# Layer 1: sorted scores transposed one unit later, index scores three per unit, keys rotated apart from queries, prompt scores on 64 rows

### What does this kernel compute?

```python
q, k, v, qi, ki, wi = jnp.split(x @ w_in, offs, axis=-1)   # widths 1024, 256, 256, 512, 64, 8
q = _rope(q.reshape(b, n, 16, 64), pos, 16)
k = _rope(k.reshape(b, n, 4, 64), pos, 16)
qi = _rope(qi.reshape(b, n, 8, 64), pos, 32)
ki = _rope(ki.reshape(b, n, 1, 64), pos, 32)[:, :, 0]
...
dots = jnp.einsum('bqhd,bkd->bqhk', bqi, ki).astype(F32)
score = jnp.einsum('bqh,bqhk->bqk', bwi.astype(F32) * idx_scale, jax.nn.relu(dots))
score = jnp.where(mask[None], score, -jnp.inf)
_, idx = lax.top_k(score, n_sel)            # 64 of 256 for prompts, 256 of 1032 for samples
...
s = jnp.einsum('bqhgd,bqkhd->bqhgk', bq, ks).astype(F32) * (HD_B ** -0.5)
p = jax.nn.softmax(jnp.where(valid[:, :, None, None, :], s, -jnp.inf), axis=-1)
o = jnp.einsum('bqhgk,bqkhd->bqhgd', p, vs)
```

### What does the change do?

The sorted scores are transposed at the fifth chunk of unit 13, and reversed at its eighth, in place of unit 12. The prompt index scores go inside and behind units 10 to 12, three to a unit. GpSimd rotates the keys of a tile by themselves when their unit is copied out, and the queries later, those of tile 1 in two halves; the load of cached keys that waited for the whole rotation now waits for the last half. In layer 1's batches the two heads of a prompt score use 64 rows each of one unpadded query tile and write two banks; zeroing that tile and the padded copy fall away. The samples' values move to another bank. In batch 0 the wait for the selection stands before the first prompt score.

```diff
@@ SyncE: loads of cached keys and values
                             if item((what, pr))[0] == item(("b_in", 4))[0] + SLOTS:
-                                sp.wait_ge(*at("rotated1", 3))
+                                sp.wait_ge(*at("queries_rotated", 4))
@@ GpSimd
-            def keys_and_queries(t):
-                rotate(t, 0, HB + KVB, 8, "cosA", "sinA")
+            def keys(t):
+                rotate(t, OFF_K, KVB, 8, "cosA", "sinA")
                 if t < 2:
...
                 pool.sem_inc(S("rotated1"), 1)
                 store_keys(t)
+
+            def queries(t, first, heads):
+                rotate(t, first * HD, heads, 8, "cosA", "sinA")
+                pool.sem_inc(S("queries_rotated"), 1)
...
-                keys_and_queries(2)
+                queries(2, 0, HB)
+                keys(2)
...
-                for u in range(4):
+                for u in range(3):
+                    add_index_scores(u)
+                pool.wait_ge(*at("qkv_evac1", 10))
+                keys(0)
+                for u in range(3, 6):
                     add_index_scores(u)
                 pool.wait_ge(*at("qkv_evac1", 12))
-                keys_and_queries(0)
-                for u in range(4, 8):
+                queries(0, 0, HB)
+                for u in range(6, 8):
                     add_index_scores(u)
-                pool.wait_ge(*at("qkv_evac1", 15))
-                keys_and_queries(1)
-                pool.memset(QZ, 0.0).then_inc(S("pq1_zero"), 1)
+                pool.wait_ge(*at("qkv_evac1", 13))
+                keys(1)
+                for j in range(2):
+                    pool.wait_ge(*at("qkv_evac1", 14 + j))
+                    queries(1, HB // 2 * j, HB // 2)
@@ TensorE
+                    if layer == 1 and m % 4 == 0:
+                        pe.wait_ge(*at("queries_rotated", 3 + m // 4))
...
                     for c in range(2):
-                        if layer == 0:
-
-                            if qt == 0 and c == 0:
-                                pe.wait_ge(*at("o0_evac", m + 1))
-                                pe.wait_ge(*at("qchunk", m * 2 + 2))
-                            rows = slice(64 * c, 64 * c + 64)
-                            ins = pe.matmul(PS[:, 6 + c, 256:256 + kw], QZ[rows, 0, 128 * qt:128 * qt + 128],
-                                            QZ[rows, 1, 0:kw], start=True, stop=True)
-                        else:
-                            ins = pe.matmul(PS[:, 7, c * 256:c * 256 + kw], QZ[:, c, 128 * qt:128 * qt + 128],
-                                            KT[:, m // 2, 0:kw], start=True, stop=True)
+                        rows = slice(64 * c, 64 * c + 64)
+                        keys = QZ[rows, 1, 0:kw] if layer == 0 else KT[rows, m // 2, 0:kw]
+                        ins = pe.matmul(PS[:, 6 + c, 256:256 + kw], QZ[rows, 0, 128 * qt:128 * qt + 128], keys,
+                                        start=True, stop=True)
...
                 for k in range(KD):
-                    if k == 6:
-                        between()
+                    if k in between:
+                        between[k]()
...
-            for n in range(10, 14):
-                if n == 12:
-                    unit(n, sorted_turn)
-                    sorted_reverse()
-                else:
-                    unit(n)
-                for u in range(2 * (n - 10), 2 * (n - 10) + 2):
-                    prompt_index_scores(u)
+            index_scores = [functools.partial(prompt_index_scores, u) for u in range(8)]
+            unit(10, {3: index_scores[0], 6: index_scores[1]})
+            index_scores[2]()
+            unit(11, {3: index_scores[3], 6: index_scores[4]})
+            index_scores[5]()
+            unit(12, {3: index_scores[6], 6: index_scores[7]})
+            unit(13, {4: sorted_turn, 7: sorted_reverse})
             unit(14)
...
                 keys_turn(b, 0)
+                if b == 0:
+                    pe.wait_ge(*at("selection", 1))
                 scores0()
                 keys_turn(b, 1)
                 scores1()
-                if b == 0:
-                    pe.wait_ge(*at("selection", 1))
...
@@ ScalarE: the copy of a prompt query
-                    if layer == 0:
-                        copy(QZ[:, 0, :], PS[:, 7, 0:256], "pq0_evac")
-                        return
-                    for c in range(2):
-                        copy(QZ[64 * c:64 * c + 64, c, :], PS[64 * c:64 * c + 64, 7, 0:256],
-                             f"pq{layer}_evac" if c else None)
+                    copy(QZ[:, 0, :], PS[:, 7, 0:256], f"pq{layer}_evac")
```

More of the change, by code:

```diff
@@ L144 @@
     "qkv_mm#": 18, "qkv_evac#": 18, "turn#_mm": 28, "turn#_evac": 28, "rotated#": 3, "out_mm#": 6, "out_evac#": 6,
-    "ple_mm#": 6, "experts_used#": 3 * NE + 1, "pq#_mm": 8, "pq#_evac": 8, "pq#_zero": 0, "ps#_mm": 16, "pmask#": 16,
+    "ple_mm#": 6, "experts_used#": 3 * NE + 1, "pq#_mm": 8, "pq#_evac": 8, "ps#_mm": 16, "pmask#": 16,
     "pmax#": 16, "pexp#": 16, "pw#": 16, "pat#_mm": 16, "pat#_evac": 16, "po#_mm": 16, "po#": 16,
@@ L749, in scores @@
                     kw = 128 * (qt + 1)
+                    if layer == 0 and qt == 0:
+                        pe.wait_ge(*at("o0_evac", m + 1))
+                        pe.wait_ge(*at("qchunk", m * 2 + 2))
                     for c in range(2):
-                        if layer == 0:
-                            if qt == 0 and c == 0:
-                                pe.wait_ge(*at("o0_evac", m + 1))
-                                pe.wait_ge(*at("qchunk", m * 2 + 2))
-                            rows = slice(64 * c, 64 * c + 64)
-                            ins = pe.matmul(PS[:, 6 + c, 256:256 + kw], QZ[rows, 0, 128 * qt:128 * qt + 128],
-                                            QZ[rows, 1, 0:kw], start=True, stop=True)
-                        else:
-                            ins = pe.matmul(PS[:, 7, c * 256:c * 256 + kw], QZ[:, c, 128 * qt:128 * qt + 128],
-                                            KT[:, m // 2, 0:kw], start=True, stop=True)
+                        rows = slice(64 * c, 64 * c + 64)
+                        keys = QZ[rows, 1, 0:kw] if layer == 0 else KT[rows, m // 2, 0:kw]
+                        ins = pe.matmul(PS[:, 6 + c, 256:256 + kw], QZ[rows, 0, 128 * qt:128 * qt + 128], keys,
+                                        start=True, stop=True)
                     ins.then_inc(S(f"ps{layer}_mm"), 1)
@@ L1192, in sorted_reverse, with unit @@
                 ins.then_inc(S("sort_mm"), 1)
-            def unit(n, between=lambda: None):
+            def unit(n, between={}):
                 j, t = B_UNITS[n]
@@ L1240, in sample_turn @@
                 pe.wait_ge(*at("rotated1", 1))
+                pe.wait_ge(*at("queries_rotated", 1))
                 pe.wait_ge(*at("token_turn_evac", 6))
@@ L1384, in batch_b @@
                 scores1()
-                if b == 0:
-                    pe.wait_ge(*at("selection", 1))
                 if b >= 1:
                     pe.wait_ge(*at("exp_done1", b))
+                    pe.wait_ge(*at("o1_evac", 4 * b))
                 for half in (1, 0):
@@ L1397, in batch_b @@
                     (values0, turn0)[half]()
-                if b >= 1:
-                    pe.wait_ge(*at("o1_evac", 4 * b))
                 for c in range(2):
@@ L1430, in batch_b @@
                             QKV[0:NS, 2, OFF_V + c * 128:OFF_V + c * 128 + 128]
-                        ins = pe.matmul(PS[64 * c:64 * c + 64, 6, 256:384], AT[0:keys, j, 64 * c:64 * c + 64], v,
+                        ins = pe.matmul(PS[64 * c:64 * c + 64, 5, 0:128], AT[0:keys, j, 64 * c:64 * c + 64], v,
                                         start=(j == 0), stop=(j == NPAGE))
@@ L1791, in _ @@
                 copy_query_chunk("pi", m)
[L1792 to L1795, removed]
+            for n in range(10, 13):
+                for u in range(3 * (n - 10), min(3 * (n - 10) + 2, 8)):
+                    prompt_index_relu(u)
                 unit(n)
-                for u in range(2 * (n - 10), 2 * (n - 10) + 2):
-                    prompt_index_relu(u)
+                if n < 12:
+                    prompt_index_relu(3 * (n - 10) + 2)
+            act.wait_ge(*at("sort_mm", 1))
+            copy(TURNED_SORTED, PS[:, 7, 0:256].rearrange("p (c r) -> p c r", c=2), "sort_evac")
+            unit(13)
             unit(14)
@@ L1811, in _ @@
                 copy(KT[:, 0:4, 128 * t:128 * t + 128], PS[:, t, :].rearrange("p (g c) -> p g c", g=4), "bt_evac_act")
-            act.wait_ge(*at("pq1_zero", 1))
             prompt_stages(1, 0)[0]()
@@ L1895, in scores @@
                     ve.wait_ge(*at(f"ps{layer}_mm", m * 2 + (qt + 1)))
-                    s3 = PS[:, 6:8, 256:256 + kw] if layer == 0 else \
-                        PS[:, 7, :].rearrange("p (c k) -> p c k", c=2)[:, :, 0:kw]
+                    s3 = PS[:, 6:8, 256:256 + kw]
```

(4 more changed lines are left out.)

### What does the profiler show before the change?

The page is one execution under the profiler, slowest core; times in us unless marked ns, Lnnn a source line. Parts: engine busy times, 40 slices in busy tenths (PEclk is TensorE's granted clock), DMA queues, the critical chain, the costliest instruction groups (busy, mean ns, idle before and its releaser), DMA issues.

```text
span 1368.2 us, 21724 instructions
## 1 busy us (share of the span) xinstructions
PE 1228.7 (90%) x7407; PEld 626.1 (46%) x7408; DVE 482.8 (35%) x1047; ACT 345.9 (25%) x755; POOL 124.0 (9%) x220
## 2 busy tenths in 40 slices
PE   7999998998879999988799988989969999988875
PEld 3445666665533333333355445656443333333333
DVE  1012555563531111111651976444251111111154
ACT  1112444443112121111123124545211112111111
POOL 1011111101000000000422232000100000000100
PEclk9999999999979999999899999999979999999988
DMA  9955799959439899999735102347546989999731
GB/s 344 420 207 204 275 357 360 367 195 357 182 141 393 295 403 402 401 401 403 244 98 190 57 15 85 117 119 250 204 184 228 377 315 402 404 399 401 295 117 39
DMA packets 144225, 364.31 MB, mean 266 GB/s; under 512 B 14832, under 2 KB 31248, under 8 KB 138784
## 3 DMA queue, kind: packets, MB, share of 16 engines
q1 hardware_dynamic: 124912, 294.18, 57.7%
q0 software_dynamic: 16560, 60.39, 12.2%
q10 hardware_dynamic: 2688, 8.91, 1.7%
HBM read 341.48 MB, written 21.97 MB: 266 GB/s over the span
## 4 chain that ended last, share of the span: by engine, by line
PE 54%; SPq 14%; DVE 10%; issue 5%; DMA 5%; ACT 2%; POOL 0%; DVEq 0%; ACTq 0%; POOLq 0%
PE PS L1005 11%; SPq L415 8%; PE PS L1026 6%; PE PS L1160 6%; PE PS L918 5%; PE PS L949 5%; PE PS L808 4%; DMA ring<-in_moe_w_up 3%; SPq L371 3%; PE PS L1220 3%; PE PS L862 2%; SPq L471 2%; DVE PR L2336 2%; DVE PR L2334 2%; PE PS L821 2%
## 5 line engine op out<-in xcount | busy, mean ns | idle before, releaser
L1005 PE MATMUL PS<-ring,QKV 128*64 128x512 f32 (+1 forms) x512 | 227.9, 593 | 22.1 <-DMA ring<-in_moe_w_up 18.3
L1008 PE MATMUL PS<-ring,QKV 128*64 128x512 f32 (+1 forms) x512 | 227.9, 593 | 0.0
L1471 ACT ACTIVATE QKV<-PS 128x512 f32<-128x512 f32 (+4 forms) x180 | 94.9, 528 | 372.1 <-PE PS L1026 106.1
L1005 PEld LDWEIGHTS PS<-ring,QKV 128*64 128x64 f32 (+1 forms) x512 | 70.4, 140 | 164.0 <-issue 156.5
L1026 PE MATMUL PS<-ring,QKV 128*64 128x512 f32 (+1 forms) x512 | 123.8, 598 | 0.2
L949 PE MATMUL PS<-X,QKV 128*64 128x512 f32 x432 | 104.6, 619 | 3.1 <-DVE QKV L2189 3.1
L2198 DVE TENSOR_TENSOR QKV<-QKV,PS 64x512 f32<-64x512 f32 (+1 forms) x32 | 21.7, 680 | 230.0 <-ACT QKV L1634 230.0
L2203 DVE COPY QKV<-PS 64x512 f32<-64x512 f32 (+1 forms) x32 | 22.2, 693 | 186.4 <-PE PS L1026 186.4
L717 PE MATMUL PS<-ring,XT 128*128 128x512 f32 (+1 forms) x320 | 87.7, 489 | 0.0
L1471 ACT ACTIVATE KP<-PS 128x512 f32<-128x512 f32 (+1 forms) x114 | 64.5, 579 | 82.8 <-PE PS L808 51.2
L1220 PE MATMUL PS<-ring,XT 128*64 128x256 f32 (+3 forms) x320 | 78.9, 452 | 1.5 <-DVE QB L2324 1.5
(11 more groups left out here) (318 smaller groups left out, 1504.4 us busy)
## 6 DMA issues: line engine op xcount, KB each, us to landing
ring<-in_moe_w_gate SPq DMA_DIRECT2D x64, 1024.0 KB, 14.3
ring<-in_moe_w_up SPq DMA_DIRECT2D x64, 1024.0 KB, 14.4
ring<-in_moe_w_down SPq DMA_DIRECT2D x32, 2048.0 KB, 15.6
ring<-in_cache_a_k SPq DMA_DIRECT2D x64, 512.0 KB, 8.6
ring<-in_cache_a_v POOLq DMA_DIRECT2D x64, 512.0 KB, 8.5
ring<-in_a_w_in SPq DMA_DIRECT2D x5, 2048.0 KB, 24.8
places<-OR POOLq DMA_DIRECT2D x8, 1024.0 KB, 17.0
ring<-in_ple_gate_w SPq DMA_DIRECT2D x4, 2048.0 KB, 17.0
```

What stands on the lines that cost most here:

```text
L1005: ins = pe.matmul(PS[0:m, 0, :], XE[:, k, 0:m], wg[:, k, :], start=(k == 0), stop=(k == KD - 1))
L1008: ins = pe.matmul(PS[p1:p1 + m, 1, :], XE[:, k, 0:m], wu[:, k, :], start=(k == 0), stop=(k == KD - 1))
L1471: ins = act.activation(dst, src, ACT.Copy) if scale is None else \
```

### How long did it take before?

| what | value |
| --- | --- |
| median of 3 runs | 1367.75 us |
| profiled execution, its time / its span | 1369.84 us / 1368.2 us |
| PE / DVE / ACT / POOL busy | 90% / 35% / 25% / 9% of the span |
| granted TensorE clock, mean | 0.958 |
| 750.00 to 798.97 us: PE busy, clock | 47.48 of 48.97 us, 0.97 |
| 798.97 to 811.60 us: PE busy, clock | 6.62 of 12.63 us, 0.73 |
| 811.60 to 826.60 us: PE busy, clock | 15.00 of 15.00 us, 1.00 |
| 826.60 to 834.70 us: PE busy, clock | 4.13 of 8.10 us, 0.76 |
| 834.70 to 954.60 us (the batches): PE busy, clock | 108.39 of 119.90 us, 0.97 |

### Faster or slower?

Run time went down by 0.7%.

The kernel after takes 1357.65 us (median of 6 runs, 1353.08 to 1358.30), the kernel before 1366.91 us over its 6 runs. The ratio is 0.993, with a 95% interval of 0.9915 to 0.9944: 9.3 us faster. The profiled execution after took 1358.3 us, its span is 1356.6 us.

What follows compares the result with a forecast made beforehand. Where the change acts, VectorE's sort and what follows it were taken to bound the kernel. Terms of 2 - 1 + 4 + 1 + 2, about 8 us of gain, gave 1360 us, range 1355 to 1366.

Steps and rivals of the forecast that it cites:

- The hole in TensorE: TensorE idle 6.02 us in unit 12 for the sort, then lower clock; filling it ends the units about 7 to 8 us earlier.
- the start of the batches: Before batch 0: scores reversed near 811 to 812, about 2 us later; first masked score at 834.3 instead of 836.22, 2 us gained.
- The start of the loads: SyncE's cached-key loads, which started at 832.11, start 8 to 9 us sooner as the last half's rotation ends near 822.5.
- The restart at the lower clock: TensorE waits some 10 us before the first masked score and restarts at the lower clock, taking back about 1 us.
- the way to a slower kernel: TensorE's lower clock lasts through the first batch, some 13 us of work doubling: about 1373 us; slower by over 0.5%, chance 0.05.
- The wait for keys: At the seventh sample's keys, the wait of about 4 us vanishes, with about 1 us of lower clock behind it.
- The 64-row scores: In the batches, overlapping score matmuls save 0.5 us each for wide ones; VectorE hides half, about 0.25 us times 8, 2 us.
- The sum: Whole kernel: 2 - 1 + 4 + 1 + 2, about 8 us gained, with the stages behind shifting along.

### Why was the prediction right, and which of its terms were off?

The prediction was 1360 us, from 8 us of gain; the kernel took 1357.65 us, with 9.3 us of gain (ratio 0.993).

**The main cause.** Two chains meet at the seventh sample's cached keys: SyncE's loads, which start when the last rotation is over, and the batches, which start when VectorE has the prompts' top 64. Before, the keys landed at 922.99 and TensorE could have used them at 919.15 (923.03 less its wait of 3.88). The change moved both chains. The loads start at 820.22 instead of 832.11 us, since the units end sooner and only half of a tile's queries is left to rotate; the first masked score comes at 830.52 instead of 836.22. After, the keys land near 911.6 and TensorE comes at 912.81. Each half alone was put to the test. With the loads held back until 831.83 and all else as changed, the kernel took 1365.22 us, 0.9998 of the kernel before (0.998 to 1.0016): the rest of the change brought nothing that could be measured without the early loads. With the early loads alone in the kernel before it took 1362.48 us, a gain of 4.1 us. Both together give 9.3.

The loads are the slower of the two chains. In the kernel after, the keys of the last three pairs of samples start at 820.22, 856.70 and 892.34 us, some 36 us apart, while two batches take 29.4. So the loads lose more than 6 us with each pair, and the last pair is where the batches catch up. The 1.2 us between 911.6 and 912.81 is all that is left: by these numbers, batches that start sooner still would gain no more than about that much (an estimate), unless the loads start sooner or follow each other faster.

**The hole in TensorE.** The prediction began with the 6.02 us that TensorE stood idle for the sort and the lower clock behind it, and let little of it reach the end. The time bears that out. With the sort's transposition back in unit 12, so that TensorE stood idle for 5.1 us again, and the loads made independent of the units, the kernel took 1356.42 us. The hole cost time because the rotation, and so the loads, waited for the units' end: with the transposition back in unit 12 and the loads still tied to the units, they started at 823.42, TensorE waited 5.5 us for the keys and ran on at the lower clock (9.3 us in all in its profile), and the time was 1361.41 us. What the hole does to VectorE is the lower clock behind it. After 5.1 us idle the next four matmuls took 3.62 us, and the first masked score came 78.65 us after the start of the sort; after 3.46 us they took 1.88, and it came after 76.27. The changed kernel, without the hole but with the later transposition, has 78.62.

**The step that was mis-sized: the start of the batches.** The prediction had the sorted scores reversed near 811 to 812, 2 us later than before, and the first masked score 2 us sooner. On the clock of the kernel before (1.11 us added) the reversal came at 809.46, against 809.01, and the first masked score at 831.63, 4.6 us sooner. One cause is the length of the units. The forecast fits units added up from the lengths of groups, 7.03 us for the 16 matmuls of a unit and 1.47 for the 8 matmuls of two index scores; these lengths hold the tail of the last matmul, which runs under the next group. The chain that ended last, in the kernel before, has 6.88 us for the 16 matmuls of a unit and 1.31 for the 8 matmuls of the scores. By that chain after, from unit 10's start at 775.91 to the sorted scores' transposition at 805.63, it was 29.7 us, where the lengths of the groups add up to 31.2 (three and a half units, four pairs of index scores and two short groups of 0.38 us). From the reversal to the end of the selection it took 9.28 us instead of 10.41. So the reversal came 0.45 us later, this part was 1.1 us shorter, and VectorE's wait of 3.92 us for GpSimd ahead of the prompts' top 64 was gone: 4.6 us.

**The start of the loads** was put 8 to 9 us sooner. On the clock of the kernel before it came at 821.33 instead of 832.11, 10.8 us sooner: the units ended 8.7 us sooner and not 7 to 8, and from the start of the last rotation to its release of the loads GpSimd was busy for 1.7 us instead of 3.8. That both chains moved some 2 us further than forecast is in part luck: had only the batches done so, TensorE would have come to the keys about 0.8 us before they landed (an estimate from these numbers).

**The restart at the lower clock** was put at 1 us. From the first masked score to the last values of batch 0 it took 15.00 us instead of 14.34: 0.7 us. The clock was 0.50 for the 5 us around it and 0.98 in the batches behind, so the way to a slower kernel, half clock through a whole batch, did not come about.

**The wait for keys** was put at 4 us and 1 us of lower clock behind it. Before, the interval with the wait took 19.74 us where the others take 14.95: 4.8 us. It is gone.

**The 64-row scores** were put at 0.25 us a batch, half of what overlapping matmuls save. In the traces the batches went from 14.91 to 15.01 us down to 14.67 to 14.75, so 0.24 us each. With the scores on 128 rows again, their padded copy with them and the banks left as changed, the period was back at 14.88 to 15.00 us, so it was the narrow scores with their single copy that shortened the batches; the overlap and the copy were not told apart. The worth in time is not shown: that kernel took 1356.46 us, no longer than the changed one, with the clock at 1.00 in its last batch where the changed kernel's profile has 0.89; the one execution of the changed kernel at a like mean clock took 1353.08.

**The sum.** The terms were added, though a race is no sum: had the change moved only one chain, the same terms would have been right and the total wrong.

### What carries over to other kernels?

Where two chains meet at one wait, write down when each arrives, not only how long the wait is: here the wait of 3.9 us, with the lower clock behind it, capped what early loads could bring alone, and all the rest brought nothing alone. An idle stretch of a busy engine is worth what the event behind it is worth: follow the end of the stretch to what it releases (here a rotation, and by it a queue of loads) before its length is counted as gain. When engine time is added up from rows of groups, take start to start, since a group's length holds a tail that the next group covers.

### What did the runs show of the hardware?

TensorE's clock in the last batch differed between profiled executions with almost the same instructions: 0.90, 0.89 and 0.89 in the kernels before, after and with the loads held back, and 1.00 in the other four. The batch took 16.03 us instead of 14.63 (the kernel after against the one with the transposition back in unit 12 and the loads made independent of the units), and the 64 matmuls of the output projection behind it 29.40 instead of 27.70 us: 3.1 us together, more than the 1.9 us that the narrow scores took off the eight batches. In the kernel after and in the one with 128 rows TensorE stood idle for the same two short waits just ahead, 0.69 and 0.42 us; what decides between the two levels was not found.

A comparison in VectorE took longer beside additions of GpSimd. The same comparison of 128x576 elements took 0.98 us before, beside two additions of GpSimd, and 0.51 us after, when GpSimd's rotation was over:

```profile
813.52 1.62 POOL L577 TENSOR_TENSOR OR<-SM,OR 128x256 f32<-128x256 f32 x2 [0.32 <-ACT SM L1472]
...
814.48 0.98 DVE L2353 TENSOR_SCALAR ring<-ring,small 128x576 f32<-128x576 f32 x1
```

```profile
812.37 0.32 POOL L549 TENSOR_TENSOR QKV<-ring 128x64 f32<-128x64 f32 x1
...
813.15 0.51 DVE L2356 TENSOR_SCALAR ring<-ring,small 128x576 f32<-128x576 f32 x1
```

The Trainium skill (Advanced Engine Details and Errata, "VectorE Performance Modes") says that VectorE's second SBUF port is shared with GpSimd and that the two block each other in its two-port modes. The two rows agree for VectorE's side; what GpSimd lost they do not show.
